# Gated keys' tiles side by side in a streamed encoder layer, and two buffers that join the ring at another tile

## The diff under test

The twelve tiles of GKEY, NKEY and NVAL stand at 8 to 11, then 24, 26, 28, 29, 32, 34, 36 and 38, instead of 8, 11, 13, 16, 19, 21, 24, 27, 29, 32, 35 and 37. The two A_late buffers join at tiles 24 and 25 instead of 28 and 29, and their loads wait until unit 25 is done (it comes behind the gates' matmuls) instead of until the last gated-key unit. The keys_gla and k_e buffers join at tiles 41 and 44 instead of 39 and 43. Five evacuation and normalization steps are placed at other unit numbers.

```diff
-LATE_SLOTS = (39, 43, 51, 54, 55, 56, 28, 29, 71, 72)
+LATE_SLOTS = (41, 44, 51, 54, 55, 56, 24, 25, 71, 72)
...
-    mixed = [(every if i % 8 in (0, 3, 5) else own).pop(0) for i in range(len(every) + len(own))]
+    at = (0, 1, 2, 3, 16, 18, 20, 21, 24, 26, 28, 30)
+    mixed = [(every if i in at else own).pop(0) for i in range(len(every) + len(own))]
...
-EVAC_AT = {15: MK, 18: MV, 33: GQ, 37: GKEY, 45: MQ, 57: NQ, 58: NKEY, 71: R0, 78: NVAL, 83: R1, 91: GV0, 99: GV1}
+EVAC_AT = {15: MK, 18: MV, 35: GQ, 37: GKEY, 45: MQ, 57: NQ, 62: NKEY, 71: R0, 80: NVAL, 83: R1, 91: GV0, 99: GV1}
...
+U_GATES = 24
...
-                                   *[(unit_done, UNITS.index((GKEY, 7)) + 1)] * 2, *[(x_added, 4)] * 2)[LATE_SLOTS.index(n)])
+                                   *[(unit_done, U_GATES + 2)] * 2, *[(x_added, 4)] * 2)[LATE_SLOTS.index(n)])
...
-                if u == 71:
+                if u == 74:
                     act.wait_ge(keyT, 2)
...
-                for n, (at, ssq, w) in enumerate(((16, ssq_mk, MD), (61, ssq_nk, ND))):
+                for n, (at, ssq, w) in enumerate(((16, ssq_mk, MD), (65, ssq_nk, ND))):
...
-                if u == 24:
+                if u == U_GATES:
                     pe.wait_ge(gate_lo, 1)
...
-                if u == 66:
+                if u == 70:
                     pe.wait_ge(k_scaled, 2)
```

## What the kernel has to compute

```python
xn = rms_norm(x, attn_norm);  proj = xn @ w_in
(g_q, g_k, g_v, g_r, g_f, g_b, n_q, n_k, n_v, m_q) = split(proj)
y_gla = gla_group(g_q, g_k, g_v, g_r, g_f, g_b, ...)   # gated linear attention, both directions, 4 heads
y_na  = natten_group(n_q, n_k, n_v, ...)               # neighbourhood attention on a 4 x 64 grid, 8 heads
y_mem = memory_group(m_q, mem, ...)                    # attention into 256 memory tokens, 4 heads
x = x + concat(y_gla, y_na, y_mem) @ w_out
h = rms_norm(x, ffn_norm);  gate, up = split(h @ w13)
x = x + (silu(gate) * up) @ w2
```

## Where the time went without the edit

| what | value |
|---|---|
| time, median of 3 runs | 573.61 us (573.0 to 574.49) |
| profiled execution, its own time | 571.09 us |
| its span on the slowest core | 569.3 us (cores: 566.7 to 569.3) |
| PE busy | 502.6 us (88%) |
| ACT, DVE, POOL busy | 130.5, 119.3, 42.8 us |
| DMA | 188.11 MB, mean 330 GB/s |
| chain that ended last | DMA 48%, PE 48%, DVE 3% |

### Profiler output for the unedited kernel

How to read it: one execution, slowest core, us unless ns; L and a number is a source line. 1 busy time by engine, 2 the same in 40 slices (tenths; PEclk the granted TensorE clock), 3 DMA queues, 4 the chain that set the end, 5 groups by cost and what they waited for, 6 DMA issues and landing times.

```text
span 569.3 us, 5870 instructions; the slowest of 8 cores (566.7 to 569.3 us)
## 1 busy us (share of the span) xinstructions
PE 502.6 (88%) x2364; PEld 240.1 (42%) x2364; DVE 119.3 (21%) x208; ACT 130.5 (23%) x220; POOL 42.8 (8%) x67
## 2 busy tenths in 40 slices
PE   7999999999999999999999787759679796867676
PEld 3888776466555663333434222212223232222122
DVE  2858844167561021011000000000000000000000
ACT  3756605474352341012010000000000010000000
POOL 2040701040301000100000000000000000000000
PEclk9888899999999999999999997898887697999999
DMA  8999998999999999999999999999999999999995
GB/s 236 339 343 338 342 328 272 299 330 344 341 340 343 340 331 342 337 344 333 343 340 344 339 342 347 336 344 342 340 347 336 344 347 335 346 329 342 342 338 172
DMA packets 23901, 188.11 MB, mean 330 GB/s; under 512 B 2689, under 2 KB 2817, under 8 KB 4930
## 3 DMA queue, kind: packets, MB, share of 16 engines
q1 hardware_dynamic: 23120, 183.27, 94.9%
q10 hardware_dynamic: 754, 4.46, 2.5%
HBM read 187.46 MB, written 0.26 MB: 330 GB/s over the span
## 4 chain that ended last, share of the span: by engine, by line
DMA 48%; PE 48%; DVE 3%; ACT 0%; issue 0%; DVEq 0%; SPq 0%; ACTq 0%
PE ps L1038 17%; PE ps L1031 16%; DMA front<-wpairs 15%; DMA keys_gla<-wstream 13%; DMA raw<-wstream 11%; DMA raw<-wpairs 7%; PE ps L1105 3%; PE ps L1299 3%; PE ps L1045 2%; DMA front<-mem_first 2%; PE ps L1051 1%; DVE w_lo L807 1%; PE ps L1223 1%; PE ps L1065 1%; PE ps L1234 1%; PE ps L1198 1%
## 5 line engine op out<-in xcount | busy, mean ns | idle before, releaser
L1038 PE MATMUL ps<-raw,x1T_s 128*64 128x512 f32 x376 | 97.7, 652 | 22.5 <-DMA raw<-wpairs 15.2
L1031 PE MATMUL ps<-w_hi,A 128*128 128x512 f32 x256 | 89.6, 420 | 2.8 <-DVE w_lo L807 2.2
L827 DVE TENSOR_TENSOR hT_s<-ps,silu_g 128x256 f32<-128x256 f32 x11 | 4.7, 425 | 289.7 <-PE ps L1045 289.7
L1038 PEld LDWEIGHTS ps<-raw,x1T_s 128*64 128x64 f32 x376 | 26.5, 147 | 82.2 <-issue 43.2
L1031 PEld LDWEIGHTS ps<-w_hi,A 128*128 128x128 f32 x256 | 51.4, 201 | 20.5 <-issue 5.4
L807 DVE TENSOR_TENSOR w_lo<-raw,w_hi 128x1024 fp32r<-128x1024 f32 x38 | 49.7, 1315 | 17.4 <-ACT w_hi L575 17.1
L1031 PE MATMUL ps<-w_lo,A 128*128 128x512 f32 x128 | 52.5, 410 | 0.0
L575 ACT ACTIVATE w_hi<-raw 128x1024 fp32r<-128x1024 f32 x38 | 39.7, 1055 | 24.2 <-PE ps L1031 24.1
L1038 PE MATMUL ps<-raw,own_x 128*64 128x512 f32 x144 | 36.3, 624 | 0.0
L784 ACT ACTIVATE gate_f<-ps,stat 128x512 f32<-128x512 f32 x11 | 7.6, 687 | 123.2 <-PE ps L1038 123.2
L1038 PE MATMUL ps<-raw,hT_s 128*64 128x512 f32 x100 | 27.0, 674 | 9.3 <-DMA raw<-wpairs 6.7
(11 more groups left out here) (216 smaller groups left out, 481.6 us busy)
## 6 DMA issues: line engine op xcount, KB each, us to landing
raw<-wstream SPq DMA_DIRECT2D x70, 1024.0 KB, 25.3
raw<-wpairs SPq DMA_DIRECT2D x17, 2048.0 KB, 43.9
A_late<-wstream SPq DMA_DIRECT2D x16, 1024.0 KB, 33.9
w_late<-wstream SPq DMA_DIRECT2D x10, 1024.0 KB, 33.9
w_late<-wpairs SPq DMA_DIRECT2D x4, 2048.0 KB, 45.6
keys_gla<-wstream SPq DMA_DIRECT2D x7, 1024.0 KB, 32.8
k_e<-wstream SPq DMA_DIRECT2D x7, 1024.0 KB, 34.0
memory<-wstream SPq DMA_DIRECT2D x6, 1024.0 KB, 38.5
```

The source lines that it names most:

```text
L1031: mm = pe.matmul(ps[:, BANK[c] + t, :], tokens(2 * q + k, part, t), w[:, s, k, :], start=q == 0 and k == 0 and n == 0, stop=q == 7 and k = ...
L1038: mm = pe.matmul(ps[k * TQ:(k + 1) * TQ, bank, :], stationary(k), raw[slot[u // 2]][:, 2 * (u % 2) + k, :], start=first, stop=last)
```

## Timing with the edit

New time over old: 1.0085, so slower.

| | before | changed |
|---|---|---|
| time, median of 4 runs each | 574.05 us (573.0 to 574.5) | 579.44 us (578.62 to 580.89) |
| ratio to before, 95% interval | 1 | 1.0085 (1.0061 to 1.011) |
| profiled execution: its time, span of the slowest core | 571.09, 569.3 us | 578.62, 576.8 us |
| spans of the eight cores, mean | 567.7 us | 574.4 us |
| start of the gates' matmuls, mean of the cores | 81.8 us | 91.0 us |

The change makes the kernel slower by 0.85%, 4.9 us (the medians themselves lie 5.4 us apart). The ratio is that of the runs, so its interval holds for it and not for single spans. In some executions some cores run at a lower clock than the rest and the time is some per cent longer; such times are left out here, which leaves the first four experiments none, three, one and one.

The account below looks back on a forecast made before the run. The prediction took the weight stream, at about 340 GB/s, to bound the kernel: stream loss of about 8.4 us against 5.6 adds 2.8 to 573.6, cut to 576.0 us, range 572.3 to 579.0.

Parts of the forecast that it names:

- What sets the end is the stream's idle time, not TensorE's work.: Whole kernel: the weight stream runs at about 340 GB/s, so only time in which it lacks a free slot counts.
- Unit 25 ends 7 to 9 us later, near 96 us: Behind the gates' matmuls: six key units of 2.8 us replace four of 1.01 and two dear ones; before, 88.5 us.
- The stream is idle from 90.5 to 98 us, 7.5 us: Weight stream after tile 22 lands near 90.5 us: idle until about 98 us, as tile 23 waits for unit 25.
- 0.9 us of thin flow ahead: Weight stream before the idle stretch that begins at 90.5 us: another 0.9 us lost to thin flow.
- Then three tiles go out at once: Load queue after unit 25 ends: three tiles are issued together, and 1.8 us of thin flow disappears.
- the thin flow of 100 to 120 us: Weight stream of the kernel before, 315 and 306 GB/s against 341: 1.8 us lost, claimed to vanish with the change.
- Nothing later gives the loss back or adds to it: After the pause: the stream is full to the end, so nothing gives the loss back; no size given.
- The sum, 8.4 us against 5.6: Stream loss: about 8.4 us after the change against 5.6 before, read from 80 to 120 us, so 2.8 added.
- another 0.4 us off: Final time: 573.6 + 2.8 was cut to 576 us for what the forecast couldn't resolve.
- 576.0 us, range 572.3 to 579.0: Whole kernel: forecast time and range; chances 0.54 slower by over 0.3%, 0.30 within 0.3%, 0.16 faster by over 0.3%.
- The other side: Key tiles at full clock, thin flow the larger loss: gap 3 us, time 571.5 us; faster by over 0.3% had 0.16.

Follow-up runs that it names:

- the first four experiments: Changed kernel with: late buffers at 28, 29 (no time); key tiles 8, 10, 11, 12 (575.15 to 576.51 us); gates' matmuls twice (579.76); four extra feed-forward matmuls (576.74).

## Review

### Why the prediction was right in direction, and where its sum missed

The cause of the measured outcome: the weight stream, which is full to the end and so never makes up a pause, stands still while the load queue waits for unit 25. A tile of weights is two units of work; a unit of the gated keys is dear, twelve matmuls and about 2.8 us, and one of the core's own chunks cheap, about 1.0 us. Eleven buffers form the ring, so tile 23 is loaded into the buffer of tile 12, which is multiplied in units 24 and 25. With the gated keys' four tiles in a row (8 to 11), that buffer comes free only behind all of them and the gates' matmuls. The gates' matmuls began at 91.0 us instead of 81.8 (mean of the cores), and from 90 to 100 us the cores moved 103 GB/s instead of 298. Against 341 GB/s that is (298 - 103) / 341 x 10, 5.7 us, of the 6.7 us by which the mean span grew. It is shown by experiment, not only read: on a chip with a clock of 1.00 from 20 to 80 us, with eight extra matmuls (about 8 us) put behind unit 15 of each kernel, the change cost 0.58%; letting tile 23 go at its split, by moving one key tile from 9 to 12, took back 0.51% with TensorE's work up to unit 25 unchanged; and joining the two late buffers at 28 and 29 again changed nothing (1.36% against 1.30% over the kernel before without the extra matmuls).

The change isn't the only source of that lateness in the measured pair. With the extra matmuls and a clock of 1.00 it made the gates' matmuls late by 6.9 us; in the measured pair they began 9.3 us later than before. The profile of the changed kernel had the lower clock there (0.81 to 0.85 from 20 to 80 us against 0.85 to 0.91), and had it from 40 to 60 us already, where both kernels do the same work (their orders differ from unit 18 on, near 69 us). How much of the 4.9 us is due to that, and whether the timed runs differed in the same way, was not tested.

Point by point:

- *What sets the end is the stream's idle time, not TensorE's work.* Right. From 240 to 560 us the slowest cores of both kernels move 340 and 341 GB/s. The 8 us of extra matmuls behind unit 15 cost the kernel before 4.1 us. Its trace with them has the stream at 244 GB/s from 90 to 100 us; that its pause near 98 us makes up the 4.1 us is argued, as the kernel without them wasn't traced on that chip.
- *Unit 25 ends 7 to 9 us later, near 96 us, since six dear units stand where four cheap and two dear ones stood.* Right: 96.8 us on the slowest core. On average the delay was 9.3 us, a little more than forecast, at the lower clock told above. With the extra matmuls, at a clock of 1.00, it was 6.9 us (83.8 to 90.8), close to what four dear units in place of four cheap ones come to: 4 x (2.8 - 1.0), 7.1 us.
- *The stream is idle from 90.5 to 98 us, 7.5 us, with 0.9 us of thin flow ahead.* Nearly right: on the slowest core it was dry from 90 to 98.75 us but for a little traffic, 8.4 us lost from 90 to 100 us and 0.4 from 80 to 90.
- *Then three tiles go out at once and the thin flow of 100 to 120 us, 1.8 us, is gone.* This is the step that failed. Three tiles did go out at 97 us, but the slowest core moved 295 and 329 GB/s there, 1.35 + 0.35 = 1.7 us lost, as before. Why the flow stays thin with several transfers in flight was not tried.
- *Nothing later gives the loss back or adds to it.* Not quite: the slowest core lost 0.7 + 0.9 us from 210 to 230 us (317 and 310 GB/s), where TensorE had fallen further behind at a clock of 0.89 from 120 to 200 us. Cores 4, 5 and 6, at 0.93 to 0.94 there, lost next to nothing, and so did the runs at 0.98 to 1.00, but also core 3 at 0.91. That the clock made it was not tested.
- *The sum, 8.4 us against 5.6, so 2.8 more.* The slowest core lost 10.4 us from 80 to 120 us and 1.6 from 210 to 230, 12.0 in all. The missing 3.6 us are the thin flow that stayed (1.7), the later loss (1.6) and 0.3 in the pause. The 5.6 was read on the slowest core alone; by the same sum over 80 to 120 us it was 3.8 us before and 9.1 after on the mean of all eight, so the average says plus 5.3, near the measured 4.9. The forecast took another 0.4 us off, to 576.0, with no row behind it.
- *576.0 us, range 572.3 to 579.0.* The change cost 4.9 us where 2.4 were forecast. By the ratio that is 578.5 us from the 573.6 of the forecast, inside the range but near its end, and the median itself, 579.44, is beyond it. The direction came by the mechanism; that the size stayed within the range owes something to luck, as two terms were missed.
- *The other side: at the full clock the gap is 3 us, the thin flow was the larger loss, and the time is 571.5.* It did not come on that chip, but half of it is what the same kernel does elsewhere: on a chip where the clock was 1.00 from 20 to 80 us, unit 25 ended at 89 to 92 us and the change cost nothing (1.0001, 0.9973 to 1.003). A gain of 2 us came nowhere.

That last point belongs to the cause. The loss is a race between TensorE finishing unit 25 and the stream landing tile 22, near 90 us by an estimate from the bytes moved. The key tiles in a row leave it no slack, and the granted clock of the first 80 us decides who wins. One execution of the changed tile order (with the late buffers joining at 28 and 29) shows it on one chip: cores 0 and 1, at a clock of 0.81 from 20 to 80 us, began the gates' matmuls near 94 us and moved 65 and 54 GB/s from 90 to 100 us, and the six cores at 1.00 began them at 83 to 84 us and moved 295 to 341.

### What to carry to other kernels

In a kernel that is bound by its stream, find for each load which piece of work frees its buffer, and compare that time with the landing of the load before it; moving dear work ahead of a cheap tile moves every load that waits for the cheap tile. A buffer that is free at a copy is worth more than one that is free at the product, so let the load that comes due during a dear stretch fall on such a tile. Extra buffers that join behind the load that is stuck don't help it, and a race that is barely won at one clock is lost at another.

### What the runs showed of the hardware

- The granted clock for nearly the same work differs from execution to execution. From 20 to 80 us the changed kernel got 0.81 to 0.85 on the eight cores in the first comparison. Seven later traces, on three chips, had 1.00 on all eight cores there. Both are near the upper of the two levels, 2.4 GHz, and not at 1.2. The Trainium skill, TensorE: Matmul & The Clock Gate, in "Seeing it yourself", tells of a limiter that "takes the whole die to K/N = 13/16", which is 0.81; the trace of the first comparison agrees with that figure. The seven traces show that TensorE can be busy without a break on all eight cores from 20 to 80 us and keep 1.00. In another trace cores 0 and 1 had 0.81 from 20 to 80 us while cores 2 and 3, of the same die, had 1.00, so here it did not take the whole die.
- The rate of the full stream, from 240 to 560 us, differed by chip: 340 to 341 GB/s in the first comparison and on the chip of the kernels with the extra matmuls, 336 to 337 on the two other chips (means of the eight cores), 1% of the time of such a kernel.
- A released load took some 2 us to show in the stream: unit 25 ended near 96.8 us on the slowest core of the changed kernel, tile 23 was issued at 96.93, and the flow is back in the slice that begins at 98.75.
